# A macaron decoder layer on eight cores: weight columns of the conditioning, four chunks begun pair by pair, plain mixer products, and a new split of the low parts

### What does this kernel compute?

```
mod = SiLU(c) @ W_ada + b_ada               # 9 vectors of 1024: shift, scale, gate for 3 stages
x = LN1(alpha*x + 1/2*(1+g1) * SwiGLU_1(x*(1+s1)+b1))       # D 1024, D_FF 2816
h = x*(1+s2)+b2 ; [q|k|v|u|B|C] = h @ W_in
   attention: window 128, 8 heads, 2 kv heads, sinks, partial rotary
   convolution: B * causal_depthwise_conv3(C * u)
x = LN2(alpha*x + (1+g2) * concat(attention, convolution) @ W_out)
x = LN3(alpha*x + 1/2*(1+g3) * SwiGLU_2(x*(1+s3)+b3))
```

### What was edited?

The stream, the conditioning and the mixer are written anew; the arithmetic of the two blocks is the same.

- **Units instead of strips.** W_ada is transposed and cut into 72 units of 128 output columns x 1024 inputs (0.5 MB, as a piece). SiLU(c) is spread over all partitions once (two small products, `cond_row`), and one operation of DVE multiplies a unit by it and sums along the row (`sum_unit`). ACT's first products and PE's sums over strips go. Gates are turned into rows by PE (`turn_gate`) and copied by ACT. Units are mixed into the stream with the pieces.
- **Four chunks begun pair by pair.** The first 16 units (shift and scale of the first stage) come in groups of four, each for two of the eight 128-row parts of h. With each group PE does that pair's part of the gate-up of chunks 0 to 3 for both tiles, in all eight banks. Then come the downs, one product behind (`FIRST_BANKS`, `down` waits for the products whose banks it takes).
- **Order of the last two chunks:** OWN of chunks 9 and 10 before HALO of both.
- **Slots.** 16 slots for raw items, chosen by when their holder ends, in all stages; the first 12 pieces of the second block are loaded and split during the mixer (`AHEAD`).
- **Plain products in the mixer.** q, k/v, B, u/C and the output projection take the raw fp32 pieces in one matmul each (`direct`), without high and low parts; u and C are computed for the 130 columns that the convolution uses.
- **LN:** gate products stay in the banks, two rounds for the root instead of three, and around the second block ACT and DVE share the work in quarters.
- **Low parts.** DVE makes all of the first block's. In the second block POOL makes those of the down pieces beyond the first 12, two of a chunk's six, DVE the four gate-up pieces', and `a_lo` stands first in DVE's order.

```diff
+FIRST = 4
+FIRST_BANKS = (6, 7, 0, 1, 2, 3, 4, 5)
+LAG0 = FC - 2
+POSITIONS = [(c, tile) for c in range(LAG0) for tile in (OWN, HALO)]
+POSITIONS += [(c, tile) for tile in (OWN, HALO) for c in (LAG0, LAG0 + 1)]
...
-RAW_SLOTS = 7
-WIDE_SLOTS = RAW_SLOTS + STRIP_SLOTS * STRIP // PIECE
+RAW_SLOTS = 16
+AHEAD = 12
...
+ON_POOL = [n for n in SECOND[AHEAD:] if (n - FFN2_0) % PER_CHUNK >= GU]
...
+def stream():
+    out = []
+    for i in range(GU):
+        out += first_units(i) + first_pieces(i)
+    out += BETWEEN[:2 * FIRST] + with_units(FIRST, EARLY_UNITS[:LEAD])
+    for c in range(FIRST, LAG0):
+        out += with_units(c + 1, loop_units(c))
+    out += with_units(FC - 1, END_UNITS) + MIXER
+    for c in range(FC - 1):
+        out += second_pieces(c)
+    out += GATE2
...
+            def direct(ps, tile, n, width, k, k_in_piece):
+                w_raw = raw_place(n).rearrange("p (k n) -> p k n", n=width)[:, k_in_piece]
+                return pe.matmul(ps, mixer_h(tile, k), w_raw, start=k == 0, stop=k == KT - 1)
...
+            for i in range(GU - 1):
+                pe.wait_ge(s_h, i + 1)
+                for p in range(2 * FIRST):
+                    gate_up(p, range(2 * i, 2 * i + 2))
+            pe.wait_ge(s_h, GU)
+            last_pair = range(KT - 2, KT)
+            gate_up(0, last_pair)
+            gate_up(1, last_pair)
+            gate_up(2, last_pair)
+            turn_product(0)
+            gate_up(3, last_pair)
+            turn_product(1)
+            gate_up(4, last_pair)
+            turn_product(2)
+            down(0)
...
+            def sum_unit(n):
+                wait_loaded(dve, n)
+                u = n - N_PIECES
+                dve.scalar_tensor_tensor(raw_place(n), raw_place(n), 1.0, cond_row[:], ALU.mult, ALU.mult,
+                                         accum_out=sums[:, u:u + 1]).then_inc(s_unit, 1)
...
+            for c in range(FIRST, LAG0):
+                own, halo = 2 * c + OWN, 2 * c + HALO
+                g, d, u = gate_pieces(c + 1), down_pieces(c + 1), loop_units(c)
+                sum_unit(u[0])
+                lo(g[0])
+                lo(g[1])
+                product(own)
+                act_lo(own - 1)
+                sum_unit(u[1])
+                lo(g[2])
+                sum_unit(u[2])
+                lo(g[3])
+                act_lo(own)
+                product(halo)
+                sum_unit(u[3])
+                lo(d[0])
+                sum_unit(u[4])
+                lo(d[1])
...
+                if c:
+                    act_lo(p - 1)
...
+                n = [m for m in n if m not in ON_POOL]
+                for m in n[:2]:
+                    lo(m)
...
+                product(p)
+                for m in n[2:]:
+                    lo(m)
...
         def _(pool):
-            for n in sorted(ON_POOL):
-                pool.wait_ge(s_hi, n + 1)
+            for n in ON_POOL:
+                pool.wait_ge(s_hi, SPLIT_AT[n] + 1)
```

More of the change, by code:

```diff
@@ new lines, in stream @@
+def stream():
[9 more added lines that the diff above has]
+    out += GATE2
+    assert sorted(out) == list(range(N_PIECES + N_UNITS))
+    return out
+STREAM = stream()
+AT = {n: i for i, n in enumerate(STREAM)}
@@ new lines, with raw_slots, raw_count @@
+RELEASED = release_table()
+def raw_slots():
+    mixer = {n: AT[MIXER[0]] + i for i, n in enumerate(MIXER_ENDS)}
+    held, slot, before = [None] * RAW_SLOTS, {}, {}
+    for n in STREAM:
+        s = min(range(RAW_SLOTS), key=lambda j: -1 if held[j] is None else mixer.get(held[j], AT[held[j]]))
+        slot[n], before[n], held[s] = s, held[s], n
+    return slot, before
+RAW_SLOT, RAW_BEFORE = raw_slots()
+def raw_count(n):
+    return sum(RAW_SLOT[m] == RAW_SLOT[n] for m in STREAM[:AT[n] + 1])
@@ L104 @@
+COL_BADA = 0
+COL_LN = COL_BADA + N_UNITS
 COL_TAPS = COL_LN + 32
@@ L108 @@
 COL_SIGN = COL_FREQ + 8
-N_ROWS = 9
+N_ROWS = 6
 COL_PICK = COL_SIGN + 1
 N_COLS = COL_PICK + N_ROWS
[L114 to L167, removed]
@@ L172 @@
[L172 to L184, removed]
-STREAM = stream()
-PLACE = {n: i for i, n in enumerate(STREAM)}
-FIRST_WIDE = PLACE[FFN2_0]
-def slot_at(i):
-    return i % RAW_SLOTS if i < FIRST_WIDE else (RAW_SLOTS + i - FIRST_WIDE) % WIDE_SLOTS
@@ L468, in _ @@
+            for n in STREAM[rows_at:]:
+                load(n)
             for i in range(2):
@@ L590, in _ @@
             pe.wait_ge(s_ident, 16)
[L591 to L602 removed]
+            pe.wait_ge(s_crow, 16)
+            for half in range(2):
+                pe.matmul(bank[half], ident[0:1, 0:1].to_broadcast([1, P]), cond_in[:, HALF * half:HALF * (half + 1)],
+                          start=True, stop=True).then_inc(s_cspread, 1)
@@ new lines, in sum_units, with group, first_affine @@
+            def sum_units(ns):
+                for n in ns:
+                    sum_unit(n)
+            def group(stage, kind, ks=slice(0, KT)):
+                at = KT * (3 * stage + kind)
+                return [a[:, first + at + ks.start:first + at + ks.stop] for a, first in ((sums, 0), (cols, COL_BADA))]
+            def first_affine(i):
+                ks = slice(2 * i, 2 * i + 2)
+                dve.wait_ge(s_unit, 4 * i + 4)
+                s, b = group(0, SC, ks)
+                step(dve.scalar_tensor_tensor(affine[:, 0, 0, ks], s, 1.0, b, ALU.add, ALU.add), False)
+                s, b = group(0, SH, ks)
+                dve.tensor_tensor(affine[:, 0, 1, ks], s, b, ALU.add).then_inc(s_aff0, 1)
```

1447 lines of the change are left out of this document (764 added, 683 removed).

### Where does the old version spend its time?

One profiled execution on the slowest core, in us unless ns is written; L12 is line 12 of the kernel. 1 busy time (PEld: TensorE's weight loads), 2 busy tenths in 40 slices (PEclk: granted clock), 3 DMA queues, 4 the chain that ended last, 5 costly groups with the idle time before them and its releaser, 6 DMA issues.

```text
span 487.7 us, 5193 instructions; the slowest of 8 cores (483.0 to 487.7 us)
## 1 busy us (share of the span) xinstructions
PE 391.4 (80%) x1782; PEld 311.2 (64%) x1782; DVE 398.5 (82%) x542; ACT 220.8 (45%) x320; POOL 146.5 (30%) x60
## 2 busy tenths in 40 slices
PE   0315569989988999997997978979739889999990
PEld 0314447768867877885875767977427667777770
DVE  2489799898996987899969997897887777978827
ACT  1143652454451534633433453354626565677610
POOL 0114350413412314214134562605732121132110
PEclk9998579999998999999999798999868898999996
DMA  8979989999999989999919147108999989999001
GB/s 226 337 240 320 318 275 257 328 330 314 343 322 335 324 253 300 318 323 297 320 57 300 56 135 240 58 16 274 344 327 292 305 255 282 320 334 341 16 0 43
DMA packets 29429, 122.84 MB, mean 252 GB/s; under 512 B 3529, under 2 KB 3785, under 8 KB 25051
## 3 DMA queue, kind: packets, MB, share of 16 engines
q1 hardware_dynamic: 29232, 122.37, 77.9%
q10 hardware_dynamic: 171, 0.14, 0.1%
HBM read 121.97 MB, written 0.52 MB: 251 GB/s over the span
## 4 chain that ended last, share of the span: by engine, by line
DVE 45%; PE 37%; issue 7%; DMA 6%; ACT 3%; DVEq 0%; SPq 0%; ACTq 0%
DVE acc L1075 15%; PE banks L477 12%; PE banks L478 11%; PE banks L479 11%; DVE w_lo L1061 9%; DMA arena<-strips_dram 6%; ACT w_hi L827 2%; DVE x_own L1168 2%; DVE h_lo L1135 1%; DVE a_lo L1157 1%; DVE sg L1352 1%; DVE h_hi L1134 1%; DVE ln_s L1170 1%; DVE x_own L1201 1%; DVE x_halo L1168 1%
## 5 line engine op out<-in xcount | busy, mean ns | idle before, releaser
L1453 POOL TENSOR_TENSOR w_lo<-raw,w_hi 128x1024 fp32r<-128x1024 f32 x46 | 120.3, 2634 | 275.8 <-ACT w_hi L827 275.8
L1075 DVE SCALAR_TENSOR_TENSOR acc<-arena,cond,acc 128x512 f32<-128x512 f32 x119 | 129.1, 1085 | 26.0 <-ACT acc L877 13.6
L827 ACT ACTIVATE w_hi<-raw 128x1024 fp32r<-128x1024 f32 x127 | 126.8, 1055 | 28.5 <-PE banks L479 18.6
L477 PE MATMUL banks<-w_hi,h_hi 128*128 128x512 f32 (+1 forms) x304 | 123.8, 407 | 15.9 <-DVE h_lo L1135 13.8
L479 PE MATMUL banks<-w_hi,h_lo 128*128 128x512 f32 (+1 forms) x304 | 120.4, 396 | 0.0
L478 PE MATMUL banks<-w_lo,h_hi 128*128 128x512 f32 (+1 forms) x304 | 120.3, 396 | 0.0
L1061 DVE TENSOR_TENSOR w_lo<-raw,w_hi 128x1024 fp32r<-128x1024 f32 x81 | 107.8, 1346 | 10.5 <-ACT w_hi L827 10.5
L477 PEld LDWEIGHTS banks<-w_hi,h_hi 128*128 128x128 f32 x304 | 59.7, 196 | 31.2 <-issue 13.9
L477 PE MATMUL banks<-w_hi,a_hi 128*128 128x512 f32 x140 | 60.9, 435 | 18.5 <-DVE a_lo L1157 18.2
L479 PEld LDWEIGHTS banks<-w_hi,h_lo 128*128 128x128 f32 x304 | 59.5, 196 | 12.3
L478 PEld LDWEIGHTS banks<-w_lo,h_hi 128*128 128x128 f32 x304 | 59.8, 197 | 11.1
(11 more groups left out here) (136 smaller groups left out, 375.1 us busy)
## 6 DMA issues: line engine op xcount, KB each, us to landing
raw<-weights_dram SPq DMA_DIRECT2D x131, 512.0 KB, 7.9
arena<-strips_dram SPq DMA_DIRECT2D x34, 1024.0 KB, 9.7
arena<-weights_dram SPq DMA_DIRECT2D x31, 512.0 KB, 7.4
x_own<-x_dram SPq DMA_DIRECT2D x1, 512.0 KB, 11.3
x_halo<-x_dram SPq DMA_DIRECT2D x1, 512.0 KB, 12.0
out_dram<-x_own SPq DMA_DIRECT2D x2, 256.0 KB, 2.1
prod<-mask_dram SPq DMA_DIRECT2D x1, 128.0 KB, 2.1
gate_row<-rows_dram ACTq DMA_DIRECT2D x1, 72.0 KB
```

Source lines behind the costliest of these rows:

```text
L477: pe.matmul(ps, st_hi, mv_hi, start=first, stop=False)
L827: act.activation(w_hi[:, n % SPLIT_SLOTS, :], raw_place(n), ACT.Copy).then_inc(s_hi, 1)
L1075: dve.scalar_tensor_tensor(a, part[:, k, :], c, a, ALU.mult, ALU.add).then_inc(s_acc, 1)
L1453: pool.tensor_tensor(w_lo[:, s, :], raw_place(n), w_hi[:, s, :].bitcast(F32), ALU.subtract).then_inc(s_lo_p, 1)
```

### How long did it take before?

| | us |
|---|---|
| runs of the kernel, median (lowest to highest) | 493.25 (491.53 to 495.05) |
| profiled execution, span of its slowest core | 487.7 |
| the other cores' spans | 483.0 to 486.9 |
| busy: PE / DVE / ACT / POOL | 391.4 / 398.5 / 220.8 / 146.5 |
| moved by DMA | 122.84 MB, mean 252 GB/s |

### Faster or slower?

Change in run time: -15.0%.

The changed kernel takes **420.01 us** (median of 5 runs, 419.74 to 437.29) where the kernel before, beside it, takes 494.92 (491.53 to 497.25): a ratio of 0.850, 95% interval 0.845 to 0.856. The forecast was 411 in a range of 388 to 446.

A forecast was written before the change was run, and what follows sets the result against it. No single engine was taken to bound all five stretches of the kernel before. First block to 218, mixer 74.5, second block 102 and tail 11.5 sum to 406; with 5.5 added, 411 us, range 388 to 446.

The forecast's parts named there:

- The start: Start of the kernel: x and four units in at 13.4 us, PE's first product at about 18.5, 17 us earlier.
- A unit: DVE's multiply and row sum over 128x1024: priced at 1.3 us, between 1.2 from below and 2.3 from above.
- The first rival: DVE's units cost 2.3 us each, so q starts 34 us later and the time is 452 us; 14%.
- First block: First feed-forward block, up to the mixer's q product: q begins at 218 us against 275.4, a gain of 57.
- the step that let the stream set q: First block: DMA brings the last gate piece at 190.4 us, split by 193.5; PE then needs 24 us until q.
- Mixer: From q to the second block: 74.5 us instead of 88.6, so the second block starts at 292.5.
- GpSimd's silence: Mixer: DVE operations no longer wait out GpSimd's, worth 11.5 us, or 13 with softmax's smaller operations.
- Second block: Second feed-forward block: 102 us against 111.4, from 95 of PE and 7 for six chunks that prefetch does not cover.
- the exclusion: Second block: low parts of GpSimd and DVE exclude each other, 9.3 us a period against PE's 8.5; six chunks pay 1.1.
- The stream's rival: Weight loads: slots gate the stream as before, at 287 GB/s, giving 449 us, or 430 at half the effect; 15%.
- PE at the low level: First block: PE waits often and runs at 0.43 us intervals; all of the block so gives 557 us; 2%.
- The change does less: Whole kernel: the change merely moves waits, q stays near 260, other parts halved, 475 us; 4%.

The follow-up runs named there:

- e7: Changed kernel with a maximum of 768 columns with themselves ahead of each unit's sum; 472.07 us, beside 437.55 of the changed kernel on that chip.
- c0: The changed kernel run again with no edit, on another chip than the result's; 437.55 us.
- e8: Changed kernel in which every load after the first 16 moves only half of its item; 437.12 us, beside 438.13 of the changed kernel.
- e4: Changed kernel in which PE waits for all four pairs of h before its first product; 454.05 us, ratio 0.919.
- e6: Changed kernel with eight slots for raw items in place of 16; 471.12 us, beside 437.55 of the changed kernel.
- e5: Changed kernel with 36 useless 128x512 subtractions on GpSimd in the mixer; 463.26 us, +25.7 on the changed kernel.
- e2: Changed kernel in which DVE makes the last chunk's product before the four sums of units that stood ahead of it; 425.25 us.
- c1: The changed kernel run once more with no edit, on another chip than the result's; 438.13 us.
- e1b: Changed kernel with no low part on GpSimd, DVE making all of the second block's; 438.41 us, beside 438.13 of the changed kernel.

### Why was the prediction right, step by step?

The sum was 406 for the span and 411 with what lies around it. The span is 418.2, so the four terms together were 12.2 us short, and the 5.5 us around it were 1.8. Of the signs, units near 1.3 us, DMA above 0.95 until 380 (0.99 from PE's start on), no 2 us shadows in the mixer and a period of 8.5 to 9.5 in the second block came (DVE's products of its chunks 2 to 9 begin 9.3 to 9.5 us apart); q was 6 us late, and PE's start before 20 us did not come (21.78).

- **The start: too early by 3.3.** x and four units were to be in at 13.4 and PE to start 5.1 us later; DVE gets the fourth unit at 16.80 and PE starts 5.0 us after it. The rate that I took from the kernel before was not kept in the first slice (226 GB/s over 12.19 us in the earlier trace rows, now 188 over 10.46):

```profile
GB/s 188 327 337 327 321 318 337 326 339 311 326 333 338 302 333 326 331 319 322 336 321 246 315 232 299 315 270 313 331 330 328 323 326 325 344 325 317 40 0 50
```

  By 16.80 that makes 10.46 x 188 + 6.34 x 327 GB/s = 4.0 MB, more than the 3.15 of x and four units: bytes of later items came in among them.

- **A unit: right.** 1.3 forecast, 1.282 measured with contention, 1.21 without, and 0.08 for the read of the sum. The first rival falls. The Trainium skill, "Vector Engine (DVE) Microarchitecture Reference", section "Points that are easy to get wrong", has this operation at half throughput on two fp32 SBUF inputs; the trace does not agree: 128x1024 takes as long as the plain subtraction of a low part, 1.22 us. The price that the rival put on a slow unit was sound: 41 us forecast, 34.5 measured in e7, and 40.5 on core 5, which has 1.00 from 100 to 180 us in both (462.6 against 422.1 in c0).
- **First block: q at 223.78, forecast 218, and the reason was wrong.** Of the 5.8 us, 3.3 are the start. The last wait for a low part ends at 198.4 (forecast 193.5) and PE has 25.4 us behind it (24). But the step that let the stream set q failed: half the bytes move q by 2 to 4 us (e8). PE's own path, which I put at 203 at best, is the whole. Its work was priced well: 184 us with the slow clock, and 185.5 read from start to start. Left out of it were the late start (3.3), PE's waits (13.2 from start to start: 6.6 for low parts of weights, 5.0 for a_lo in the first downs, 1.6 without a cause in the trace) and 3.1 in small gaps: 21.8 + 185.5 + 13.2 + 3.1 = 223.6. The two paths end within a few us of each other, so the wrong one gave a good number: that is luck.
- **Order and slots.** Without the order pair by pair q is 31 us later (e4). I gave the slots the credit for the stream; e6 shows them worth nothing for q, and 30 us in the mixer, where my sum let the prefetch cost nothing and named no slot.
- **Mixer: 74.1, forecast 74.5.** The total is right; its terms are only partly proved. GpSimd's silence was put at -13. In e5 1 us of GpSimd costs DVE 0.49 us (27.6 / 55.9); the kernel before had 46.88 us of it there, so by that rate it was up to 23, an estimate that carries the rate over to another mix of operations. If it holds, something else gives 10 us less than I took, and the right total is partly luck. The price of a plain product is not it: the eight records from 223.78 on stand 0.43 us apart, 0.86 for a product of two records as in the earlier trace rows, and one of 130 columns takes 0.22 (128 records, 0.112 apart), both as forecast. What else was not tried.
- **Second block: 108.5, forecast 102.** The step that failed is the end of the block, at which my sum put nothing; the exclusion was priced too high, and not too low. PE's waits in the block, and DVE and POOL before three of them, in order of time on core 4 (1.00):

```profile
321.40 0.50 PE L517 MATMUL banks<-w_hi,a_hi 128*128 128x512 f32 x1 [1.48 <-DVE a_lo L1265]
...
348.59 0.50 PE L517 MATMUL banks<-w_hi,a_hi 128*128 128x512 f32 x1 [0.40 <-DVE a_lo L1265]
...
351.53 5.75 POOL L1600 TENSOR_TENSOR w_lo<-raw,w_hi 128x1024 fp32r<-128x1024 f32 x2 [2.27 <-ACT w_hi L922]
351.73 6.64 DVE L1172 TENSOR_TENSOR w_lo<-raw,w_hi 128x1024 fp32r<-128x1024 f32 x2
358.29 0.41 DVE L1265 TENSOR_TENSOR a_lo<-banks,a_hi 128x256 fp32r<-128x256 f32 x1
358.76 0.50 PE L517 MATMUL banks<-w_hi,a_hi 128*128 128x512 f32 x1 [1.39 <-DVE a_lo L1265]
...
387.64 3.40 DVE L1178 SCALAR_TENSOR_TENSOR raw<-raw,cond_row 128x1024 f32<-128x1024 f32 x1
390.97 3.42 DVE L1178 SCALAR_TENSOR_TENSOR raw<-raw,cond_row 128x1024 f32<-128x1024 f32 x1
394.78 0.50 PE L517 MATMUL banks<-w_hi,a_hi 128*128 128x512 f32 x1 [0.81 <-DVE a_lo L1265]
...
399.23 0.41 DVE L1261 TENSOR_TENSOR prod<-sg,banks 128x256 f32<-128x256 f32 x1
399.69 0.69 PE L599 MATMUL banks<-ident,prod 128*128 128x128 f32 x2 [3.25 <-DVE prod L1261]
...
401.04 0.63 PE L519 MATMUL banks<-w_hi,a_lo 128*128 128x512 f32 x1
401.46 0.63 PE L517 MATMUL banks<-w_hi,a_hi 128*128 128x512 f32 x1
```

  Read from start to start, PE's own work in the block is 94.8 us; my 95 had 2 us of slow clock in it. Within the chunks PE waits in three places for an a_lo behind stretched low parts, 3.9 us in all (a wait counts a little more from start to start than in the brackets), where my sum had 7. That 7 did not follow from its own figures either: 9.3 against 8.5 is 0.8 for each of six chunks, 5 in all, and not 1.1. The period of 9.3 did come; that PE pays the difference in every chunk did not. The last chunk costs 6.3: 1.1 for an a_lo behind two stretched units, 3.4 for the last product, ahead of which seven units stand in DVE's order, and 1.9 of slower intervals behind that wait (0.43 us from 401.04 to 401.46; the granted clock is 0.5 there after PE has waited 3.25 us). The first matmuls of the block, which start slow, a wait for the first product and small gaps make up the other 3.6. Two of the seven units are stretched by 2.2 us each beside GpSimd, so part of the 6.3 may be exclusion too; at 1.00 no run without GpSimd tells them apart, and e2 shows that moving the product alone only moves the wait.

  A second step failed with it: "a_lo goes first in DVE's order now, which removes the wait of the earlier trace rows". It is first in its chunk, and so it stands behind the last two low parts of the chunk before. A pair of low parts beside GpSimd takes 6.64 us instead of 2.3, a_lo begins behind it at 358.29, and PE behind a_lo. On GpSimd a low part takes 3.149 us, against the 2.40 of the earlier trace rows. The low parts of DVE between 302 and 386 us, with GpSimd at 1.00 (core 4 of the result), with GpSimd at 0.81 (core 5 of c1), and without it at 0.81 (core 5 of e1b; count | busy us, mean ns):

```profile
L1172 DVE TENSOR_TENSOR w_lo<-raw,w_hi 128x1024 fp32r<-128x1024 f32 x37 | 73.6, 2031 | 1.0 <-ACT w_hi L922 0.9
```

```profile
L1172 DVE TENSOR_TENSOR w_lo<-raw,w_hi 128x1024 fp32r<-128x1024 f32 x34 | 46.3, 1401 | 5.8 <-ACT w_hi L922 5.8
```

```profile
L1172 DVE TENSOR_TENSOR w_lo<-raw,w_hi 128x1024 fp32r<-128x1024 f32 x52 | 60.7, 1221 | 7.7 <-ACT w_hi L922 7.6
```

  At 1.00, 37 low parts cost DVE 73.6 us; all 55 of the stretch, the 18 of GpSimd with them, would take it 67 alone (55 x 1.221, an estimate). At 0.81 the same program pays 46.3 for 34 and saves 14 against the 52 of e1b. So what GpSimd's help costs depends on how the two engines' operations fall together. The Trainium skill, "SBUF — State Buffer", section "Who interferes with whom", has a waiting operation sit out the other engine's whole one; the trace agrees: the two low parts of each engine that begin at 351.53 and 351.73 are done together at 358.37, 6.84 us, where one after another they take about 7.2 (2 x 2.40 + 2 x 1.22).

- **Tail: 11.8, forecast 11.5.** Around the span: 1.8 instead of 5.5, taken from a profiled run and a median that were not the same execution; the kernel before lies 2.0 to 2.2 us above its slowest core's span in the runs of the experiments, where both were taken of one execution.
- **The stream's rival** falls on the result (1.00 and 325 GB/s to q), and e8 shows that the stream had room even so. **PE at the low level** did not come, but a granted clock of 0.81 did, in c0 and c1, and moved the time to 437.6 and 438.1, within the range. On the cores that have it in the first block q starts at 234.3 to 236.6, at the 235 that I had named as the limit. I had priced the clock as all or nothing; the case that occurs is between. **The change does less** falls.

### What carries over to other kernels?

A transfer queue that is busy all the time need not be the bound: halve the bytes before you plan around it. Cutting the first dependent operation into parts that PE can begin on was worth 31 us here with this order of loads, and eight more slots were worth 33 us, nearly all of it in the mixer, where DVE gives slots back late. Work given to GpSimd to relieve DVE has to be priced at the clock that PE will run at: at 0.81 it took work off DVE, at 1.00 DVE paid more for the 37 low parts that it kept than all 55 would have cost it by the estimate above. And add up what stands ahead of the last product: the second block lost 6 us there, nearly as much as the whole miss of that term.

### What did the runs show of the hardware?

The granted clock has a steady value between the two levels of 1.2 and 2.4 GHz: 0.81, with 0.26 us from one 512-column matmul to the next where 1.00 gives 0.227, and every interval alike. Core 0 of c1, four stretches:

```profile
26.00:30.00 4.00, 4.00 (x19) 3.31 (x18) 3.60 (x10) 0.34 (x1) 0.00 (x0) 1.00 1.02 368
34.00:38.00 4.00, 4.00 (x17) 3.33 (x16) 3.63 (x6) 1.06 (x1) 0.00 (x0) 0.81 0.98 351
186.00:190.00 4.00, 4.00 (x20) 3.36 (x20) 3.02 (x5) 3.15 (x5) 0.00 (x0) 0.81 0.93 320
194.00:198.00 4.00, 4.00 (x19) 3.20 (x18) 3.82 (x6) 2.68 (x3) 0.00 (x0) 1.00 1.00 300
```

PE is busy throughout on both sides of the fall and of the return. Half the DMA traffic left it at 0.81 (e8, core 7, 310 to 380 us: DMA share 0.51), and cores of one die differ in one execution (c1, 100 to 180 us: 0.81 on cores 0 and 1, 1.00 on 2 and 3). What decides it was not found. It costs 15 us in the first block, where PE is the bound, and only 5 in the second, where at 1.00 PE waits for DVE anyway (113.5 against 108.5, means of the cores of c0 and c1 and of the result).
